# Seven-product form for 30 of the second MLP product's 64 groups, with a reordered end of each pass

### Which function is being tuned?

```python
x = layer_norm(DEEPNORM_ALPHA * x + attn_out, ln1_g[l], ln1_b[l])
hdn = jnp.square(jax.nn.relu(jnp.einsum('bsd,df->bsf', x, w_ff1[l])))   # 2048 -> 8192
ff_out = jnp.einsum('bsf,fd->bsd', hdn, w_ff2[l])                       # 8192 -> 2048
x = layer_norm(DEEPNORM_ALPHA * x + ff_out, ln2_g[l], ln2_b[l])
```

### What does the change do?

- Chunk 1 gives two groups in seven-product form to each pass of the first part instead of one, and chunk 14 gives one to the third pass too: 7 + 7 + 8 + 8 = 30 groups instead of 6 + 6 + 7 + 8 = 27. The hidden blocks of chunk 1 get three more sums (14 blocks, not 11).
- The first three passes then end in one plain group. The fourth is ordered as before.
- The low banks are drained in two steps: `drain_low` combines them into `mid` (four banks' worth, three operations), which frees them, and `add_low` adds `mid` to y1 in one operation later. The factor alpha moves to `add_high`.
- At the end of passes one and three VectorE's order becomes: split of the last plain group, sums of the next group, drain, splits, own blocks, then the high banks with the next plain group's two split halves between and behind them, then `add_low`.

Left out of the diff below: moved SBUF homes (`hidden`, `mid`, `diag`, `small`, `ident_t`, `own`), the new semaphore `low_added`, and `round_sums` written as a loop with the same operations.

```diff
@@ -68,8 +68,9 @@
 VALUES_AFTER = [CHUNK_END[i] for i in VALUE_CHUNK]
 FF_PARTS = ((0, 7), (7, 16))
 FAST_CHUNKS = range(1, CHUNKS_FF - 1)
-MIXED = CHUNKS_FF - 2
-BLOCKS = [12 if c == MIXED else 11 if c in FAST_CHUNKS else 8 for c in range(CHUNKS_FF)]
+DOUBLE = 1
+FAST_PAIRS = [t for c in FAST_CHUNKS for t in ((TPC * c, TPC * c + 2) if c == DOUBLE else (TPC * c + 2,))]
+BLOCKS = [2 * TPC + 3 * len([t for t in FAST_PAIRS if t // TPC == c]) for c in range(CHUNKS_FF)]
 HID_AT = [2 * sum(BLOCKS[FF_PARTS[c >= FF_PARTS[0][1]][0]:c]) for c in range(CHUNKS_FF)]
 HALF = D_MODEL // 2
 FF1_PART = UPH * FF_PARTS[0][1]
@@ -78,10 +79,8 @@
 def pass_order(part, half):
 
     tiles = [t for c in range(*FF_PARTS[part]) for t in (TPC * c, TPC * c + 2)]
-    fast = [t for t in tiles if t % TPC == 2 and t // TPC in FAST_CHUNKS]
+    fast = [t for t in tiles if t in FAST_PAIRS]
     opens_plain = (part, half) == (1, 0)
-    if opens_plain:
-        fast.remove(TPC * MIXED + 2)
     plain = [t for t in tiles if t not in fast]
     order = plain[:2] if opens_plain else []
     for t, u in zip(fast, plain[len(order):]):
...
@@ -460,7 +460,11 @@
 
         n = UPH * i + k
         if n < FF1_PART + SLOTS:
-            sp.wait_ge(plain_split, 2 * PLAIN_END[1] - (4 if n < FF1_PART + 2 else 2))
+            last = PART_END - 3 if n < FF1_PART + 2 else PART_END - 2
+            if FAST[last]:
+                sp.wait_ge(fast_split, 3 * (NTH[last] + 1))
+            else:
+                sp.wait_ge(plain_split, 2 * (NTH[last] + 1))
         else:
             sp.wait_ge(w_split, U_FF1 + n - (SLOTS - 1))
         slot = ff1_raw(n)[0]
@@ -832,7 +836,8 @@
 
             p, t = PAIRS[q]
             part, half = PASSES[p]
-            c, g = t // TPC, NTH[q]
+            c, g, b = t // TPC, NTH[q], 2 * (t % TPC)
+            more = 8 if b else 11
             first, last = g == (FAST_END[p - 1] if p else 0), g == FAST_END[p] - 1
             opens = q == PASS_START[p]
 
@@ -849,19 +854,19 @@
             if first:
                 low_free(p)
             pe.wait_ge(fast_split, 3 * g + 1)
-            three(low_ps[:, 1, :], c, 9, *of_sum(0), first, last)
-            three(low_ps[:, 2, :], c, 8, *of_sum(1), first, last).then_inc(fast_used, 1)
+            three(low_ps[:, 1, :], c, more + 1, *of_sum(0), first, last)
+            three(low_ps[:, 2, :], c, more, *of_sum(1), first, last).then_inc(fast_used, 1)
             pe.wait_ge(fast_split, 3 * g + 2)
-            three(low_ps[:, 3, :], c, 10, *of_sum(2), first, last)
+            three(low_ps[:, 3, :], c, more + 2, *of_sum(2), first, last)
             pe.wait_ge(fast_split, 3 * g + 3)
-            three(low_ps[:, 0, :], c, 4, *of_own(0), first, last)
+            three(low_ps[:, 0, :], c, b, *of_own(0), first, last)
             if opens:
                 high_free(p, 3)
-            three(high_ps[:, 3, :], c, 7, *of_sum(3), opens, False).then_inc(fast_used, 1)
+            three(high_ps[:, 3, :], c, b + 3, *of_sum(3), opens, False).then_inc(fast_used, 1)
             if opens:
                 high_free(p, 0)
-            three(high_ps[:, 0, :], c, 11 if c == MIXED else 5, *of_own(1), opens, False)
-            three(high_ps[:, 1, :], c, 6, *of_own(2), opens, False).then_inc(fast_used, 1)
+            three(high_ps[:, 0, :], c, b + 1, *of_own(1), opens, False)
+            three(high_ps[:, 1, :], c, b + 2, *of_own(2), opens, False).then_inc(fast_used, 1)
 
         def plain_products(q, n, tt, half, opens, last, part=slice(0, NC), bank=None):
 
@@ -1152,6 +1157,8 @@
         def copy_low_part(i):
             act.wait_ge(w_used, UPH * i + (U_FF1 + UPH))
             act.wait_ge(hid_split, i)
+            if i == FF_PARTS[1][0]:
+                act.wait_ge(low_added, 2)
             act.activation(hidden[:, 0:2 * TPC, :].rearrange("p (k h) t -> p k (h t)", h=TT),
                            banks_of(i)[:, :, SEQ:2 * SEQ], ACT.Copy).then_inc(hid_copied, 1)
 
...
@@ -1217,8 +1223,16 @@
 
             act.wait_ge(fast_used, 3 * FAST_END[p])
             if p:
-                act.wait_ge(low_drained, p)
-            act.activation(mid[:, 0, :], low_ps[:, 0, :], ACT.Copy).then_inc(first_copied, 1)
+                act.wait_ge(low_added, p)
+            act.activation(mid[:, 1, :], low_ps[:, 0, :], ACT.Copy).then_inc(first_copied, 1)
+
+        def next_pass(p):
+
+            q = PASS_END[p]
+            round_pair(q - 1)
+            copy_first(p)
+            round_sums(q)
+            round_own(q)
 
         relu_first(0)
         for k in range(SLOTS, UPH - 1):
@@ -1242,9 +1256,11 @@
             round_pair(q)
         round_hidden(FF_PARTS[0][1] - 1)
         for q in range(6, PART_END):
-            if q in (PASS_END[0] - 1, PASS_END[1] - 1):
-                copy_first(PAIRS[q][0])
-            round_pair(q)
+            if q == PASS_END[0] - 1:
+                next_pass(0)
+            elif q != PASS_START[1]:
+                round_pair(q)
+        copy_first(1)
 
         for n in range(FF1_PART, FF1_PART + SLOTS):
             round_late(n)
@@ -1265,8 +1281,9 @@
         round_hidden(FF_PARTS[1][1] - 1)
         for q in range(PART_END + 6, len(PAIRS)):
             if q == PASS_END[2] - 1:
-                copy_first(2)
-            round_pair(q)
+                next_pass(2)
+            elif q != PASS_START[3]:
+                round_pair(q)
         copy_first(3)
 
         for tt in range(TT):
@@ -1602,14 +1619,20 @@
                 return
             f = FAST_CHUNKS.index(i)
             dve.wait_ge(hid_powered, f + 1)
-            dve.tensor_tensor(hidden[:, 8:10, :], hidden[:, 5:6, :].to_broadcast([P, 2, P]),
-                              hidden[:, 4:8:3, :], ALU.subtract).then_inc(hid_formed, 1)
-            dve.wait_ge(hid_formed, 2 * f + 1)
-            dve.tensor_tensor(hidden[:, 10, :], hidden[:, 4, :], hidden[:, 9, :],
-                              ALU.subtract).then_inc(hid_formed, 1)
-            dve.wait_ge(hid_formed, 2 * f + 2)
-            dve.tensor_tensor(hidden[:, 11 if i == MIXED else 5, :], hidden[:, 6, :], hidden[:, 10, :],
-                              ALU.subtract).then_inc(hid_squared, 1)
+            pairs = [t for t in FAST_PAIRS if t // TPC == i]
+            for t in pairs:
+                n, b = FAST_PAIRS.index(t), 2 * (t % TPC)
+                more = 8 if b else 11
+                dve.tensor_tensor(hidden[:, more:more + 2, :],
+                                  hidden[:, b + 1:b + 2, :].to_broadcast([P, 2, P]),
+                                  hidden[:, b:b + 4:3, :], ALU.subtract).then_inc(hid_formed, 1)
+                dve.wait_ge(hid_formed, 2 * n + 1)
+                dve.tensor_tensor(hidden[:, more + 2, :], hidden[:, b, :], hidden[:, more + 1, :],
+                                  ALU.subtract).then_inc(hid_formed, 1)
+                dve.wait_ge(hid_formed, 2 * n + 2)
+                ins = dve.tensor_tensor(hidden[:, b + 1, :], hidden[:, b + 2, :], hidden[:, more + 2, :],
+                                        ALU.subtract)
+            ins.then_inc(hid_squared, 1)
 
         def split_hidden(i):
             dve.wait_ge(hid_rounded, i + 1)
@@ -1623,14 +1646,14 @@
             dve.tensor_tensor(w_lo[:, slot, :], w_raw[:, ff1_raw(n)[0], :], w_hi[:, slot, :].bitcast(F32),
                               ALU.subtract).then_inc(w_split, 1)
 
-        def split_plain(q):
+        def split_plain(q, which=(0, 1)):
 
             n = NTH[q]
             hi, lo = plain_home(n)
             if n == PLAIN_END[-1] - 1:
                 dve.wait_ge(fast_used, 3 * (FAST_END[2] + LAST_AFTER))
                 dve.wait_ge(plain_used, PLAIN_END[2] + LAST_AFTER)
-            for b in range(2):
+            for b in which:
                 cols = slice(b * HALF, (b + 1) * HALF)
                 dve.wait_ge(plain_rounded, 2 * n + b + 1)
                 dve.tensor_tensor(lo[:, cols], pair_raw(q)[:, cols], hi[:, cols].bitcast(F32),
@@ -1681,48 +1704,54 @@
 
         def drain_low(p):
 
+            dve.wait_ge(first_copied, p + 1)
+            dve.tensor_tensor(mid[:, 0, :], mid[:, 1, :], low_ps[:, 3, :], ALU.subtract).then_inc(
+                mid_made, 1)
+            dve.wait_ge(mid_made, 2 * p + 1)
+            dve.tensor_tensor(mid[:, 3, :], mid[:, 0, :], low_ps[:, 2, :], ALU.subtract).then_inc(
+                mid_made, 1)
+            dve.wait_ge(mid_made, 2 * p + 2)
+            dve.tensor_tensor(mid[:, 0:4:2, :], low_ps[:, 1:2, :].to_broadcast([P, 2, NC]),
+                              mid[:, 0:4:3, :], ALU.subtract).then_inc(low_drained, 1)
+
+        def half_of(p):
+            return slice(PASSES[p][1] * HALF, (PASSES[p][1] + 1) * HALF)
+
+        def add_low(p):
+
+            dve.wait_ge(low_drained, p + 1)
+            if p < len(PASSES) - 1:
+                dve.wait_ge(y2_summed, 3 * (p + 1))
+            mine = y1[:, :, half_of(p)]
+            dve.tensor_tensor(mine, mine, mid[:, :, :].rearrange("p (t b) n -> p t (b n)", t=TT),
```

(81 more changed lines are left out.)

### What did one profiled run look like?

The page is one execution under the profiler, slowest core; times in us unless marked ns, Lnnn a source line. Parts: engine busy times, 40 slices in busy tenths (PEclk is TensorE's granted clock), DMA queues, the critical chain, the costliest instruction groups (busy, mean ns, idle before and its releaser), DMA issues.

```text
span 1088.7 us, 13929 instructions
## 1 busy us (share of the span) xinstructions
PE 1084.2 (100%) x5611; PEld 921.5 (85%) x5611; DVE 809.7 (74%) x890; ACT 571.6 (52%) x723; POOL 24.6 (2%) x43
## 2 busy tenths in 40 slices
PE   9999999999999999999999999999999999999998
PEld 8888888888888888888888888888888888888886
DVE  6587757666656685676699898666776678889998
ACT  6487757565554524445465454344454455554561
POOL 1000101010000000000000000000000000000000
PEclk9999999999999999999999999999999999999999
DMA  9757655557555825655656557466666655655852
GB/s 305 261 181 223 187 183 159 177 177 239 173 162 169 287 97 165 189 189 176 226 178 232 194 194 243 157 185 191 190 175 209 213 176 195 230 195 193 288 214 78
DMA packets 108047, 213.83 MB, mean 196 GB/s; under 512 B 6784, under 2 KB 38016, under 8 KB 107472
## 3 DMA queue, kind: packets, MB, share of 16 engines
q1 hardware_dynamic: 107216, 209.61, 59.5%
q0 software_dynamic: 624, 3.21, 1.0%
q10 hardware_dynamic: 144, 0.13, 0.0%
HBM read 210.83 MB, written 2.10 MB: 196 GB/s over the span
## 4 chain that ended last, share of the span: by engine, by line
PE 98%; DVE 1%; issue 0%; ACT 0%; DVEq 0%
PE low_ps L793 11%; PE low_ps L630 10%; PE high_ps L793 9%; PE high_ps L815 8%; PE high_ps L813 8%; PE high_ps L814 8%; PE low_ps L526 6%; PE low_ps L522 6%; PE low_ps L524 6%; PE low_ps L799 5%; PE high_ps L799 5%; PE low_ps L635 5%; PE low_ps L813 2%; PE low_ps L815 2%; PE low_ps L814 2%; PE high_ps L571 1%
## 5 line engine op out<-in xcount | busy, mean ns | idle before, releaser
L1299 DVE TENSOR_TENSOR w_lo<-w_raw,w_hi 128x1024 fp32r<-128x1024 f32 x175 | 213.3, 1223 | 135.9 <-ACT w_hi L972 134.7
L972 ACT ACTIVATE w_hi<-w_raw 128x1024 fp32r<-128x1024 f32 x175 | 185.2, 1060 | 191.1 <-PE low_ps L526 70.8
L793 PE MATMUL low_ps<-x1T,w_hi 128*128 128x512 f32 x512 | 177.3, 393 | 0.0
L793 PE MATMUL high_ps<-x1T,w_hi 128*128 128x512 f32 x448 | 155.0, 393 | 0.0
L630 PE MATMUL low_ps<-xT,w_hi 128*128 128x512 f32 x448 | 144.2, 398 | 0.0
L799 PE MATMUL low_ps<-x1T,w_lo 128*128 128x256 f32 x512 | 139.3, 278 | 0.0
L1623 DVE TENSOR_TENSOR w_lo<-w_raw,w_hi 128x1024 fp32r<-128x1024 f32 x72 | 87.2, 1224 | 64.5 <-ACT w_hi L1171 64.5
L1171 ACT ACTIVATE w_hi<-w_raw 128x1024 fp32r<-128x1024 f32 x72 | 76.1, 1060 | 88.7 <-PE low_ps L793 43.4
L799 PE MATMUL high_ps<-x1T,w_lo 128*128 128x256 f32 x448 | 122.1, 278 | 0.0
L815 PE MATMUL high_ps<-w_hi,hid 128*128 128x512 f32 x290 | 112.4, 388 | 0.0
L813 PE MATMUL high_ps<-w_hi,hid 128*128 128x512 f32 x290 | 112.4, 388 | 0.0
(11 more groups left out here) (216 smaller groups left out, 1909.1 us busy)
## 6 DMA issues: line engine op xcount, KB each, us to landing
w_raw<-in_w_ff SPq DMA_DIRECT2D x208, 512.0 KB, 4.4
w_raw<-in_w_in SPq DMA_DIRECT2D x93, 512.0 KB, 3.8
more_raw<-in_w_ff SPq DMA_DIRECT2D x42, 512.0 KB, 5.3
w_raw<-in_w_out SPq DMA_DIRECT2D x32, 512.0 KB, 3.7
x_raw<-in_x_turned SPq DMA_DIRECT2D x8, 256.0 KB, 5.6
y<-in_x SPq DMA_DIRECT2D x8, 256.0 KB, 4.7
side_raw<-in_w_ff SPq DMA_DIRECT2D x4, 512.0 KB, 6.8
w_raw<-in_w_in SPq DMA_DIRECT2D x6, 256.0 KB, 4.8
```

The lines of the kernel that those rows point to most:

```text
L793: return pe.matmul(banks[:, b, :], w_hi[:, slot, cols], x1T[:, t, :, :].rearrange("p h t -> p (h t)"), start=(t == 0 and not lows_open), s ...
L972: act.activation(w_hi[:, slot, :], w_raw[:, slot, :], ACT.Copy).then_inc(w_rounded, units)
L1299: dve.tensor_tensor(w_lo[:, slot, :], w_raw[:, slot, :], w_hi[:, slot, :].bitcast(F32), ALU.subtract).then_inc(w_split, units)
```

### What were the times without the change?

| | before |
|---|---|
| time, median of 3 executions | 1090.58 us (1090.52 to 1090.99) |
| span of the profiled execution | 1088.7 us |
| TensorE matmul busy | 1084.2 us, 5611 matmuls |
| TensorE weight load busy | 921.5 us |
| VectorE busy | 809.7 us (74%) |
| ScalarE busy | 571.6 us (52%) |
| mean granted TensorE clock | 1.000 |
| chain that ended last | TensorE 98%, VectorE 1% |

### Faster or slower?

New time over old: 1.0045, so close to no change.

| | before | after |
|---|---|---|
| time, median | 1090.62 us (1090.52 to 1090.99) | 1095.65 us (1095.44 to 1095.83) |
| ratio to before | 1 | 1.0045, 95% interval 1.0032 to 1.0057 |
| span of the profiled execution | 1088.7 us | 1094.0 us |
| TensorE matmuls, busy | 5611, 1084.2 us | 5602, 1084.8 us |
| VectorE busy | 809.7 us | 823.3 us |

The kernel became slower by 5.0 us, 0.45%. Nine matmuls are gone, but TensorE's busy time did not fall, since a matmul lasts 0.39 us and the next starts after 0.227: the first 0.16 us of a wait is covered by that tail and counts as busy. A matmul that had to wait is also recorded longer, 0.50 us.

A forecast was written before the change was run, and what follows sets the result against it. TensorE was taken to set the time, with added waits for VectorE behind the first and third passes: 1090.6 - 2.0 + 2 x 3.9 = 1096.4 us, stated as 1096.0 us; range 1092.5 to 1098.0 us.

The forecast's parts named there:

- TensorE bounds the stretch and nine matmuls are worth 2.0 us: Where the change acts, TensorE's matmuls start 0.2267 us apart without a gap; three more seven-product groups save 9 matmuls, 2.0 us.
- A chain of VectorE without a gap makes TensorE wait about 3.9 us at each of two ends: Behind passes one and three, the second seven-product group's own blocks come at T+26.3, wanted at T+22.4: 3.9 us wait each.
- may be shorter: Some waits behind the first and third passes could be shorter, so 1096.0 us was forecast instead of the sum, 1096.4 us.
- No wait behind the second pass: Behind the second pass hidden units follow, whose splits stay ahead, so no wait was expected there.
- Each of the extra plain groups used to give it room: At a pass's end, extra plain groups gave VectorE room, 2.0 us idle at the first end; now one of 5.43 us remains.

### Why the prediction came close, and where it missed

**Main cause, shown.** The kernel became 5.0 us slower because TensorE now waits for VectorE behind the ends of the first and third passes, 3.6 and 3.7 us, against 2.0 us for nine matmuls less. VectorE's operations run in the order they are written, and the second seven-product group of the new pass needs weight sums that stand in that order behind the drain of the low banks, the splits, the additions of the high banks and the addition of the low banks to y. How late they come sets the wait. Times below are of the first end, counted from the first matmul of the second pass. TensorE, if nothing held it, would want the second group's own blocks after 21 + 24 + 9 matmuls at 0.227 us, at 12.2 us. TensorE's wait is what the distances of its matmul starts have over 0.227 us, summed over the stretch.

| kernel | second group's sums begin | its own blocks split | TensorE's waits |
|---|---|---|---|
| before | 4.9 us | 11.8 us | 0 |
| after | 8.7 us | 15.6 us | 3.6 us |
| after, low addition left out | 6.6 us | 13.5 us | 1.5 us |
| after, low addition in four pieces in later periods | 6.5 us | 13.4 us | 1.4 us |
| after, drain and low addition left out | 5.0 us | 11.9 us | 0 |
| three plain groups at the end, new order | 8.7 us | 15.6 us | 3.5 us |
| three plain groups, drain and low addition first | 4.9 us | 11.8 us | 0 |

In every row with a wait, the wait is what the third column has over 12.2 us and 0.2 us more, and it is zero where the column has less. The 0.2 us are the start behind the split (636.94 to 637.00 in the kernel after) and the matmuls that follow a held one late (last section). With the low bank work left out at the two ends the kernel took 1088.39 us, against 1095.65 us with it.

The Trainium skill says the same of the order: its page "PSUM — Partial Sum Buffer", section "Engine vs sequencer instructions", calls the queues of ScalarE and VectorE strict FIFO. The traces agree: with three plain groups and the new order, the last seven-product group was done at 605.9 us (16.3 us, its three plain groups, before the next pass's first matmul at 622.21), and ScalarE, held by a wait for another buffer, copied that group's first low bank only at 613.50.

**TensorE bounds the stretch and nine matmuls are worth 2.0 us: held.** The kernel without the low bank work took 2.3 us less than before (ratio 0.9970 to 0.9989); in the profiled executions 0.28 us of that arose at the kernel's start, which the change doesn't touch, and 2.04 us behind it. The step from start to start, 0.227 us, was the right price; the duration in the rows, 0.39 us, would have given 3.5 us.

**A chain of VectorE without a gap makes TensorE wait about 3.9 us at each of two ends: the mechanism held, the size was 0.2 to 0.3 us too large.** The waits measured 3.6 and 3.7 us. The chain was reckoned with 19.4 us from the start of the last seven-product group to the second group's sums and took 18.9 (630.01 less 621.30, and 10.2 for the two groups in between). The drain took 2.58 us and not 2.7, the split sums 2.27 and not 2.4, the low addition 2.20 to the next start and not 2.4. Against these 0.5 us too many stand 0.2 us that were not counted, the late matmuls behind a held one. With the two waits as measured the sum gives 1095.9 us. That 1096.0 us lies so close to the measured 1095.65 us is in part luck: 0.4 us had been taken off the sum of 1096.4 us for waits that "may be shorter", with no row behind the figure.

The low addition's own 2.28 us can be set beside a page: the Trainium skill, "VectorE: DVE Perf Modes", section "The TRN2 errata — SBUF-src ops pay a fixed extra latency per instruction", gives (N + 151)/0.96 ns for a float32 addition, 2291 ns for 2048 elements. The trace agrees, with 2280 to 2291 ns.

**No wait behind the second pass: held.** The hidden units that follow there started without one. From the end of the second pass to the start of the third, every matmul starts 2.27 us later than before, which is the first end's 3.6 us less the 1.4 us of six matmuls; in between nothing is added.

**"Each of the extra plain groups used to give it room": only half true, and this step missed.** The explanation rested on the number of plain groups at the end. With three of them put back at the end of the first two passes and all else as changed, the kernel took 1097.48 us, 1.8 us more than the changed one (six matmuls are 1.4, and 0.2 arose in the kernel's first 22 us, ahead of all that was changed), and the wait of 3.5 us at the first end stayed. Room needs the order too: with the order of the kernel before at the first end, the drain and the low addition in front of the last plain split, the same kernel took 1093.71 us and had no wait at that end. In the new order the drain and the split share one queue with a wait for a buffer that comes free only as the plain group two ahead is done. With just one plain group the split of it doesn't wait, but then the 10.2 us between the two seven-product groups are too short for what the end adds. No run has one plain group at the end together with the order of before, so how much of the wait that order alone would take away there stays open.

### What carries over to other kernels?

An engine at 75% over the span can be the bound for 20 us: add up its work in program order between two points that the busiest engine waits for, at each stage's boundary. Work that nothing waits for soon, such as a final addition, is to stand behind what is waited for: cut into four pieces and put into later periods, the same addition cost 3.3 us less. It was free where a period had 1 us to spare (9.1 us of VectorE's work in 10.2), and cost 0.9 us in the last pass, where a period came to 10.44 us. And slack is used only if the work that could fill it stands ahead of the wait that makes it.

### What did the runs show of the hardware?

- After a wait TensorE's second matmul started 0.33 us after the first and not 0.227 (633.87 and then 634.20; 637.00 and then 637.33), and the third 0.235 us after the second (634.44), so each wait cost some 0.12 us more than the delay of the held matmul's start. Starts that came only 0.07 to 0.26 us late, which the summed view doesn't list, cost 0.2 to 0.4 us. At 623.35 in the kernel after, a matmul started just 0.01 us late, but it was recorded with 0.50 us, and the next one came 0.34 us after it. I had not counted this; it is in the 3.6 and 3.7 us.
- Two VectorE operations of 512 elements with no dependence started 0.60 us apart though each lasts 0.68 us (before, at 607.08 and 607.68), and 0.72 us apart where the second waits for the first (616.69 and 617.41 after). A chain of dependent operations is thus longer than the sum of independent ones by 0.12 us a link. The two independent ones:

```profile
607.08 0.68 DVE L1691 SCALAR_TENSOR_TENSOR y<-y,low_ps 128x512 f32<-128x512 f32 x1
607.68 0.69 DVE L1694 TENSOR_TENSOR mid<-low_ps,mid 128x512 f32<-128x512 f32 x1
```
